# One hybrid decoder step on one core: k and v chunks ahead of q, and their rows turned by VectorE block transposes and DMAs

## What was changed

The chunks of a head come in the order k (0 to 3), v (4 to 11), q (12 to 15), gate, output. VectorE transposes k and v in blocks of 32 by 32, and DMAs put the blocks in place: k's in 16 DMAs inside SBUF, v's in four DMAs to a scratch in DRAM and two back. The decay of k is applied where its rows are rounded. The scores are all made behind chunk 17, and behind chunk 18 the product with the incoming states comes ahead of the product with v. The columns of `w_v` are permuted on the host so that v's blocks fall in order.

```diff
-EARLY = (4, 9)
+EARLY = (4, 16, 17)
...
-KS_AT = {17: (0, 1, 2), 18: (3, 4, 5), 19: (6, 7), 20: (8, 9), 21: (10, 11)}
+KR_AT = {9: 0, 10: 1, 11: 2, 12: 3}
+V_OUT, V_BACK = 16, 18
+KS_AT = {14: (0, 1, 2), 15: (3, 4, 5), 20: (6, 7, 8), 21: (9, 10, 11)}
...
+        k_pad = raws[:, 0:DKB * TP].rearrange("p (d n) -> p d n", d=DKB)
+        k_raw = k_pad[:, :, 0:T]
+
+        k_tr = raws[:, DKB * TP:2 * DKB * TP].rearrange("p (t n) -> p t n", t=TB)
+        v_tr = vt_yn[:, 0:DVB * TP].rearrange("p (t n) -> p t n", t=TB)
         gate = raws[:, 0:DVB * N].rearrange("p (d n) -> p d n", d=DVB)
...
+        def by_quarter(rows, quarter_first):
+
+            return rows.rearrange("p (a d e) -> p a d e" if quarter_first else "p (d a e) -> p a d e", a=4, d=DKB)
+
+        def rows_in(engine, dst, src, n, sem, b):
+
+            ms = 3 if b < 3 else 2
+            for a in range(4):
+                engine.dma_start(dst[32 * b:32 * b + 32, 0:ms, n * a:n * a + n],
+                                 src[32 * a:32 * a + 32, b:b + 4 * ms - 3:4, :]).then_inc(sem.sem, 16)
...
+                    if i in KR_AT:
+                        sp.wait_ge(k_bt.sem, k_bt.at(h))
+                        rows_in(sp, k_r, k_tr, DKB * 32, kr_in, KR_AT[i])
+                    if i == V_OUT:
+                        sp.wait_ge(p_dve.sem, p_dve.at(h, 6))
+                        for a in range(4):
+                            sp.dma_start(v_dram[:, :, P * a:P * a + P].rearrange("t p e -> p t e"),
+                                         v_tr[32 * a:32 * a + 32, :, :]).then_inc(vd_out.sem, 16)
+                    if i == V_BACK:
+                        sp.wait_ge(vd_out.sem, vd_out.at(h, vd_out.per))
+                        tiles = v_dram.rearrange("t p n -> (t p) n")
+                        sp.dma_start(v_r[:, 0:2, :], tiles[0:2 * P, :].rearrange("(m p) n -> p m n", m=2)).then_inc(vr_in.sem, 16)
+                        sp.dma_start(v_r[0:TP - 2 * P, 2, :], tiles[2 * P:TP, :]).then_inc(vr_in.sem, 16)
                     load_chunk(0, h, CPH, i, w_head[h, i])
-                    if i == 17:
-                        sp.wait_ge(kn_l.sem, kn_l.at(h, 3))
...
-                    if i == 4:
+                    if i == 16:
 
                         act.wait_ge(q_rot.sem, q_rot.at(h, 2))
                         act.copy(q_hi, q_raw).then_inc(q_h.sem, 1)
-                    if i == 8:
+                    if i == 4:
                         act.wait_ge(k_rot.sem, k_rot.at(h, 2))
                         act.copy(kt_hi, k_raw).then_inc(k_h.sem, 1)
-                    if 10 <= i <= 16 and i % 2 == 0:
-
-                        g = 4 + (i - 10) // 2
+                    if i == 9:
+                        act.wait_ge(kr_in.sem, kr_in.at(h, kr_in.per))
+                        act.wait_ge(tab_in.sem, h * 16 + 16)
+                        for m in range(3):
+                            rows = KEY[m][1]
+                            act.activation(by_quarter(k_hi[0:rows, m, :], False), by_quarter(k_r[0:rows, m, :], True), ACT.Identity,
+                                           scale=tab[0:rows, KD_AT + m:KD_AT + m + 1]).then_inc(kn_h.sem, 1)
+                    if i == 17:
+                        act.wait_ge(vr_in.sem, vr_in.at(h, vr_in.per))
+                        for m in range(3):
+                            rows = KEY[m][1]
+                            act.copy(v_hi[0:rows, m, :], v_r[0:rows, m, :]).then_inc(vn_h.sem, 1)
...
-                        act.copy(v_t[:, g - 4, :], bank_p[g % 2][:, 0:T]).then_inc(p_act.sem, 1)
...
+                        act.wait_ge(sc_done.sem, sc_done.at(h, 3))
+                        act.activation(gate[:, g - 8, :], bank_p[g % 2][:, 0:N], ACT.Silu).then_inc(p_act.sem, 1)
+                    if i == 18:
                         for m in range(3):
...
-
-
-                            rows = KEY[m][1]
-                            src = (bank_r[3][0:rows, 256 * m:256 * m + 256] if m < 2 else bank_r[4][0:rows, 0:256])
-                            act.wait_ge(kt_done.sem, kt_done.at(h, m + 1))
-                            act.copy(k_hi[0:rows, m, :], src).then_inc(kn_h.sem, 1)
-                    if i in (13, 14):
-                        for m in ((0, 1), (2,))[i - 13]:
...
-                    if i == 17:
-                        for m in range(3):
-                            rows = KEY[m][1]
-                            act.wait_ge(vt_done.sem, vt_done.at(h, m + 1))
-                            if m < 2:
-                                act.copy(vq[:, m, :], bank_r[m][:, :]).then_inc(vq_set.sem, 1)
-                            act.copy(v_hi[0:rows, m, :], bank_r[m][0:rows, :]).then_inc(vn_h.sem, 1)
...
-                        q_or_k(0, bank_p[0], q_raw, q_t, q_rot, CUT)
+                        q_or_k(0, bank_p[0], k_raw, k_t, k_rot, 0)
                     if i == 4:
                         dve.wait_ge(w_lu.sem, w_lu.at(h, 4))
+                        q_or_k(1, bank_p[1], k_raw, k_t, k_rot, 0)
+                        dve.wait_ge(k_rot.sem, k_rot.at(h, 2))
+                        dve.transpose(k_tr.rearrange("p t (d e) -> p d t e", d=DKB),
+                                      k_pad.rearrange("p d (t e) -> p d t e", e=32)).then_inc(k_bt.sem, 1)
+                    if i == 5:
+                        dve.wait_ge(k_h.sem, k_h.at(h))
+                        TT(kt_lo, k_raw, f(kt_hi), ALU.subtract).then_inc(k_l.sem, 1)
+                    if 6 <= i <= 12 and i % 2 == 0:
+
+                        d = (i - 6) // 2
+                        dve.wait_ge(w_lu.sem, w_lu.at(h, i))
+                        dve.transpose(v_tr[:, :, 32 * d:32 * d + 32],
+                                      bank_p[d % 2][:, 0:TP].rearrange("p (t e) -> p t e", e=32)).then_inc(p_dve.sem, 1)
+                    if i == 9:
+                        dve.wait_ge(tab_in.sem, h * 16 + 16)
+                        for m in range(3):
+                            rows = KEY[m][1]
+                            dve.wait_ge(kn_h.sem, kn_h.at(h, m + 1))
+                            for d in range(DKB):
+                                dve.scalar_tensor_tensor(by_quarter(k_lo[0:rows, m, :], False)[:, :, d], by_quarter(k_r[0:rows, m, :], True)[:, :, d],
+                                                         tab[0:rows, KD_AT + m:KD_AT + m + 1], by_quarter(f(k_hi[0:rows, m, :]), False)[:, :, d],
+                                                         ALU.mult, ALU.subtract).then_inc(kn_l.sem, 1)
+                    if i == 14:
+                        dve.wait_ge(w_lu.sem, w_lu.at(h, 14))
+                        q_or_k(0, bank_p[0], q_raw, q_t, q_rot, CUT)
+                    if i == 16:
+                        dve.wait_ge(w_lu.sem, w_lu.at(h, 16))
                         q_or_k(1, bank_p[1], q_raw, q_t, q_rot, CUT)
-
...
-                    if i == 9:
-                        dve.wait_ge(k_rot.sem, k_rot.at(h, 2))
-                        dec = tab[:, KD_AT:KD_AT + T].unsqueeze(1).to_broadcast([P, DKB, T])
-                        TT(k_dec, k_raw, dec, ALU.mult).then_inc(k_d.sem, 1)
-                    if i == 12:
+                    if i == 17:
                         for m in range(3):
                             rows = KEY[m][1]
-                            src = (bank_r[3][0:rows, 256 * m:256 * m + 256] if m < 2 else bank_r[4][0:rows, 0:256])
-
-                            dve.wait_ge(kn_h.sem, kn_h.at(h, max(m + 1, 2)))
-                            o, hi = k_lo[0:rows, m, :], f(k_hi[0:rows, m, :])
-                            TT(o, src, hi, ALU.subtract).then_inc(kn_l.sem, 1)
-                    if i in (13, 14):
-                        ms = ((0, 1), (2,))[i - 13]
+                            dve.wait_ge(vn_h.sem, vn_h.at(h, m + 1))
+                            TT(v_lo[0:rows, m, :], v_r[0:rows, m, :], f(v_hi[0:rows, m, :]), ALU.subtract).then_inc(vn_l.sem, 1)
+                    for ms in ((0, 1), (2,)) if i == 18 else ():
...
-                    if i == 10:
-
-                        pe.wait_ge(k_d.sem, k_d.at(h))
-
-                        pe.wait_ge(s_new.sem, s_new.at(h, 0))
-                        for m, (t0, rows) in enumerate(KEY):
-                            bank, c0 = (bank_r[3], 256 * m) if m < 2 else (bank_r[4], 0)
-                            for d in range(DKB):
-                                x = turn(bank[0:rows, c0 + P * d:c0 + P * d + P], k_dec[:, d, t0:t0 + rows])
-                            x.then_inc(kt_done.sem, 1)
-                    if i in (11, 13):
+                    if i == 17:
                         pe.wait_ge(q_l.sem, q_l.at(h))
                         pe.wait_ge(k_l.sem, k_l.at(h))
-                        for m in ((0, 1), (2,))[(i - 11) // 2]:
+                        pe.wait_ge(s_new.sem, s_new.at(h, 0))
+                        for m in range(3):
                             (t0, rows), (c0, n), bank = KEY[m], SC[m], bank_r[(1, 2, 0)[m]]
                             for d in range(DKB):
```

(166 more changed lines are left out.)

## What the kernel has to compute

```python
proj = h @ w_in                               # 2048 -> q 2048, k 2048, v 4096, g 4096
q, k, v, g = split(proj)                      # 8 heads, dk 256, dv 512
q = rotary(q, pos) * dk ** -0.5
k = rotary(k, pos)
# one chunk, with the incoming state S
scores = einsum('bhld,bhmd->bhlm', q, k) * dmask
out = einsum('bhlm,bhmv->bhlv', scores, v) + einsum('bhld,bhdv->bhlv', q, S) * q_decay
S_new = S * s_decay + einsum('bhmd,bhmv->bhdv', k * k_decay, v)
yn = group_norm(out)
mixer = (silu(g) * yn) @ w_out
```

## Baseline

| | |
|---|---|
| median time | 1681.27 us |
| profiled execution | 1679.0 us (span) |
| TensorE busy | 1660.5 us, 99% |
| VectorE busy | 1028.6 us, 61% |
| ScalarE busy | 607.6 us, 36% |
| mean granted TensorE clock | 0.996 of full |
| median landing of a weight chunk of a head | 4.2 us |

### One profiled run, no edit

One profiled execution on the slowest core, in us unless ns is written; L12 is line 12 of the kernel. 1 busy time (PEld: TensorE's weight loads), 2 busy tenths in 40 slices (PEclk: granted clock), 3 DMA queues, 4 the chain that ended last, 5 costly groups with the idle time before them and its releaser, 6 DMA issues.

```text
span 1679.0 us, 30207 instructions
## 1 busy us (share of the span) xinstructions
PE 1660.5 (99%) x11024; PEld 1598.1 (95%) x11024; DVE 1028.6 (61%) x1581; ACT 607.6 (36%) x863; POOL 170.8 (10%) x240
## 2 busy tenths in 40 slices
PE   9999999999999999999999999999999999999996
PEld 9989989989989999998998998999999999999995
DVE  5456556646646636655655664877766666666465
ACT  4333332333333333333333233543333434333333
POOL 1001100100100100100110110420100000000343
PEclk9999999999999999999999999999999999999998
DMA  8447737745854864864774774445754444444442
GB/s 340 152 147 263 265 127 258 281 142 199 302 168 163 283 214 157 288 238 148 263 264 126 260 280 132 138 142 166 256 168 147 142 147 153 138 151 141 150 149 100
DMA packets 97047, 325.25 MB, mean 194 GB/s; under 512 B 13168, under 2 KB 17904, under 8 KB 96960
## 3 DMA queue, kind: packets, MB, share of 16 engines
q1 hardware_dynamic: 76608, 248.71, 44.3%
q0 software_dynamic: 20352, 75.24, 13.2%
HBM read 275.53 MB, written 40.52 MB: 188 GB/s over the span
## 4 chain that ended last, share of the span: by engine, by line
PE 98%; ACT 1%; DVE 0%; DMA 0%; POOL 0%; issue 0%; SPq 0%; ACTq 0%; DVEq 0%; POOLq 0%
PE proj L1262 25%; PE proj L1267 25%; PE proj L1263 25%; PE proj L1422 4%; PE proj L1430 4%; PE proj L1423 4%; PE qs L1385 2%; PE side L1253 1%; PE side L1288 1%; PE side L1246 1%; PE side L1248 1%; PE side L1247 1%; PE qs L1246 0%; PE qs L1247 0%; PE qs L1248 0%; ACT residual L661 0%
## 5 line engine op out<-in xcount | busy, mean ns | idle before, releaser
L1262 PE MATMUL proj<-x_hi,w_hi 128*128 128x322 f32 (+2 forms) x2512 | 766.7, 316 | 0.1
L1263 PE MATMUL proj<-x_lo,w_hi 128*128 128x322 f32 (+2 forms) x2512 | 759.1, 313 | 0.0
L781 DVE TENSOR_TENSOR w_lo<-w_raw,w_hi 128x1024 fp32r<-128x1024 f32 x416 | 513.4, 1237 | 153.8 <-ACT w_hi L530 111.9
L530 ACT CAST w_hi<-w_raw 128x1024 fp32r<-128x1024 f32 x416 | 435.9, 1050 | 454.1 <-PE proj L1263 265.1
L1262 PEld LDWEIGHTS proj<-x_hi,w_hi 128*128 128x128 f32 x2512 | 473.8, 189 | 13.7 <-issue 11.1
L1263 PEld LDWEIGHTS proj<-x_lo,w_hi 128*128 128x128 f32 x2512 | 473.4, 188 | 0.4
L1267 PE MATMUL proj<-x_hi,w_lo 128*128 128x322 f32 (+2 forms) x2512 | 428.8, 313 | 0.3 <-DVE w_lo L781 0.3
L1267 PEld LDWEIGHTS proj<-x_hi,w_lo 128*128 128x128 f32 x2512 | 389.7, 189 | 0.5 <-DVE w_lo L781 0.5
L1422 PE MATMUL proj<-qk_or_z,w_hi 128*128 128x322 f32 x480 | 146.4, 316 | 0.2
L1423 PE MATMUL proj<-qk_or_z,w_hi 128*128 128x322 f32 x480 | 144.0, 311 | 0.0
L810 DVE SCALAR_TENSOR_TENSOR state_update<-state_update,state_decay_of_head,side 128x512 f32<-128x512 f32 x128 | 95.2, 744 | 14.4 <-PE side L1288 11.8
(11 more groups left out here) (207 smaller groups left out, 1303.4 us busy)
## 6 DMA issues: line engine op xcount, KB each, us to landing
w_raw<-w_head SPq DMA_DIRECT2D x256, 512.0 KB, 4.2
w_raw<-w_conv SPq DMA_DIRECT2D x128, 512.0 KB, 3.5
state_update<-s_in POOLq DMA_DIRECT2D x64, 512.0 KB, 7.3
s_out<-state_update POOLq DMA_DIRECT2D x64, 512.0 KB, 5.0
te_for_q_or_prompt_state<-s_in SPq DMA_DIRECT2D x32, 512.0 KB, 9.2
w_raw<-w_cout SPq DMA_DIRECT2D x32, 512.0 KB, 3.5
s_prompt<-te_for_q_or_prompt_state POOLq DMA_DIRECT2D x8, 512.0 KB, 3.6
head_table<-tables POOLq DMA_DIRECT2D x8, 441.0 KB, 5.2
```

The lines of the kernel that those rows point to most:

```text
L530: act.copy(w_hi[:, i % SPL, :], w_raw[:, i % RAW, :]).then_inc(w_h.sem, 1)
L781: TT(w_lo[:, i % SPL, :], w_raw[:, i % RAW, :], f(w_hi[:, i % SPL, :]), ALU.subtract).then_inc(w_l.sem, 1)
L1262: mm(bank[:, 0:n], wh[:, k, :], rhs_h(k), start=(first and k == 0), stop=False)
L1263: x = mm(bank[:, 0:n], wh[:, k, :], rhs_l(k), start=False, stop=False)
```

## On the chip

New time over old: 0.9898, so faster.

The changed kernel takes 1664.36 us (median of four runs, 1663.97 to 1665.46) against 1681.19 us before: a ratio of 0.9898, with a 95% interval from 0.9884 to 0.9912. That is 16.8 us less. The profiled execution has a span of 1663.9 us (1679.0 before); it took 1665.46 us, 1.1 us over the median of its four, and the spans differ by 15.1 us only.

What follows compares the result with a forecast made beforehand. TensorE was taken to bound the kernel end to end (chain 98% TensorE). Transposes leaving its stream save 14.5 us over eight heads, two seams about 1 us; nearly all arrives: 1666 us, between 1661 and 1675.

Steps and rivals of the forecast that it cites:

- The cause: In TensorE's stream: only what leaves it counts, with no new wait; 18 transposes per head leave, 1.81 us per head.
- the turns' price: TensorE's transposes per head: six of k hold it 0.58 us, twelve of v 1.23 us; 14.5 us over eight heads.
- two places where side work no longer begins: Two seams between projection and side work on TensorE go as well, an estimate of 1 us in all.
- q between chunk 15 and the scores: Tightest new place: q's last half after chunk 15, scores after chunk 17; 4 to 5 us of work fits about 7.5.
- The room of the trips: DMA trips of k and v: several landings of some 4 us each, against two to four chunks of room.
- The other side: Rows of k or v land late, ScalarE holds w_hi, TensorE stands about 3 us per head: 1690 us; slower 0.10.

## Review

### Why the forecast held, and which step of it did not

The forecast was 1666 us, from 1661 to 1675; the kernel takes 1664.36 us.

**The cause.** The change is faster because 18 transposes per head, the turns of k and v, no longer stand in TensorE's stream. With 18 turns of a constant tile per head given back to TensorE, and everything else as changed, the kernel took 1679.65 us against 1680.96 us before, so all but 1.3 us of the gain was gone. With each turn done twice in the kernel before it took 1696.76 us, 15.8 us more. The rival, that the new order of the chunks or the copies spared on ScalarE bring the gain, would have kept the first of these near 1665 us.

**The sum.** The forecast took the turns' price from the start of the first to the start of what follows the last, 0.58 and 1.23 us per head, 14.5 us in all, and added 1 us for two places where side work no longer begins. The total came within 2 us, but in part by luck: the turns were priced too low, and the places were the wrong source for the rest. The period of a head, from the start of one matmul to its start in the next head, fell by 2.05 us, from 134.34 to 132.29. With the 18 turns given back it rose again by 1.92 us. With 18 more turns in the kernel before, and no new place, it rose by 1.99 us. That is 0.11 us for a turn, over 15 us in all, and leaves nothing for the places.

TensorE's timeline before shows what the distance from start to start leaves out. Six turns together last 0.82 us and one lasts 0.27, so they start 0.11 us apart. The projection step behind them starts only 0.03 us after the last turn, and the step after that 0.23 us later (318.87 and 319.10), where about 0.155 us is usual. The extra 0.08 us of that step are most of the price of the last turn, and no cost of the place.

```profile
318.29 0.82 PE L1253 MATMUL side<-constants,qk_raw_or_gate 128*128 128x128 f32 x6
...
318.84 0.27 PE L1253 MATMUL side<-constants,qk_raw_or_gate 128*80 128x128 f32 x1
318.87 0.40 PE L1262 MATMUL proj<-x_hi,w_hi 128*128 128x336 f32 x1
319.10 0.32 PE L1263 MATMUL proj<-x_lo,w_hi 128*128 128x336 f32 x1
```

The remaining 0.13 us per head, about 1 us in all, come with the rest of the change. The traces show a difference of that size at the start of chunk 9 (a chunk is one load of 512 KB of weights). Before, ScalarE rounds k ahead of the rounded weights of that chunk (w_hi), which are ready at 310.70 us, and TensorE starts the chunk late, at 310.76: from the third-last step of chunk 8 to the second of chunk 9 it takes 0.77 us (310.25 to 311.02). After, it takes 0.63 us (308.08 to 308.71). No run changes this alone. ScalarE and TensorE before, then TensorE after:

```profile
308.99 0.76 ACT L580 CAST qk_or_z<-qk_raw_or_gate 128x672 fp32r<-128x672 f32 x1 [6.21 <-DVE qk_raw_or_gate L861]
309.65 1.05 ACT L530 CAST w_hi<-w_raw 128x1024 fp32r<-128x1024 f32 x1
...
310.25 0.63 PE L1267 MATMUL proj<-x_hi,w_lo 128*128 128x336 f32 x3
310.76 0.42 PE L1262 MATMUL proj<-x_hi,w_hi 128*128 128x336 f32 x1
311.02 0.32 PE L1263 MATMUL proj<-x_lo,w_hi 128*128 128x336 f32 x1
```

```profile
308.08 0.64 PE L1303 MATMUL proj<-x_hi,w_lo 128*128 128x336 f32 x3
308.56 0.32 PE L1298 MATMUL proj<-x_hi,w_hi 128*128 128x336 f32 x1
308.71 0.32 PE L1299 MATMUL proj<-x_lo,w_hi 128*128 128x336 f32 x1
```

The Trainium skill, "TensorE: Matmul & The Clock Gate", Part 4: PE-mode transpose, gives about 275 ns for a 128x128 transpose of bf16 within one kernel. The trace agrees on the duration of one, here of fp32 (272 ns median before), but in a row they start 0.11 us apart. By durations the sum would have been 18 x 0.272 x 8 = 39 us, more than twice what was measured.

**q between chunk 15 and the scores.** The last half of q is ready after chunk 15 and the scores want it after chunk 17; the forecast gave this work of VectorE and ScalarE 4 to 5 us of 7.5. In the trace after, the last half of the rotation starts at 334.16 us, q's remainder (q_lo) ends at 337.49 and the weight remainder behind it at 338.62; the scores start at 341.07. This step was right, 4.5 us for all, in a room of 7.1 us (333.96, when TensorE passes to chunk 16, to 341.07).

**The room of the trips.** The forecast priced the trips of k and v by DMAs at several landings of some 4 us each, against two to four chunks of room, some 7.5 to 15 us. For k that price was wrong, and the kernel was lucky to be inside the room. With the new DMAs issued two chunks later the kernel took 1719.35 us; with each of them made twice, 1743.06 us. What was left out is the time in which the queue issues. VectorE has turned k's blocks at 292.23 us. In the changed kernel's timeline of the DMA queue the 16 transfers of k then run back to back, with only weight loads between, from 292.26 to 304.84 us:

```profile
292.26 2.70 SPq L330 DMA_DIRECT2D y_fold_or_k_rows<-qk_raw_or_gate  x4
295.22 0.37 SPq L340 DMA_DIRECT2D w_raw<-w_head  x1
295.64 2.51 SPq L330 DMA_DIRECT2D y_fold_or_k_rows<-qk_raw_or_gate  x4
298.42 0.37 SPq L340 DMA_DIRECT2D w_raw<-w_head  x1
298.84 2.52 SPq L330 DMA_DIRECT2D y_fold_or_k_rows<-qk_raw_or_gate  x4
301.62 0.38 SPq L340 DMA_DIRECT2D w_raw<-w_head  x1
302.05 2.79 SPq L330 DMA_DIRECT2D y_fold_or_k_rows<-qk_raw_or_gate  x4
```

The last lands some 4 us later, so the trip takes 16.7 us, of which 12.6 us are issue. ScalarE, in its timeline of the same kernel, waits for it with the rounded rows of k (k_hi) ahead of the w_hi of chunk 10, in this head and the next:

```profile
308.97 1.31 ACT L622 ACTIVATE k_hi<-y_fold_or_k_rows,head_table 128x256 fp32r<-128x256 f32 x3 [3.99 <-DMA y_fold_or_k_rows<-qk_raw_or_gate]
310.18 1.04 ACT L566 CAST w_hi<-w_raw 128x1024 fp32r<-128x1024 f32 x1
...
441.98 1.31 ACT L622 ACTIVATE k_hi<-y_fold_or_k_rows,head_table 128x256 fp32r<-128x256 f32 x3 [4.73 <-DMA y_fold_or_k_rows<-qk_raw_or_gate]
443.19 1.98 ACT L566 CAST w_hi<-w_raw 128x1024 fp32r<-128x1024 f32 x2
```

That w_hi is ready at 311.22 us and TensorE starts chunk 10 at 312.29: 1.07 us of room. In the next head it is ready at about 444.2 and wanted at 444.55, 0.3 us, the least of the eight heads. In the first head there are 2.8 us, the most (44.85 against 47.66). v's trip did have the room: issued two chunks later, it makes ScalarE wait 0.2 us in all.

**The other side.** The forecast's strongest rival was this path: rows that land late hold ScalarE, ScalarE holds the next w_hi, and TensorE stands about 3 us per head, for 1690 us. With the rows two chunks later, the period of a head is (1071.8 - 91.9)/7 = 139.99 us, 7.70 us over the changed kernel. In the first head TensorE waits 1.4 us; in the other seven it waits 37.7 us, 5.4 us each. In the chunk behind such a wait it loses about 2.2 us more at half the clock (5.89 us in place of 3.73), together 7.6 us. So the rival was named rightly, and it was nearer and dearer than it was priced. Its reason was not the main one: it had the rows late behind the weight loads, but the three loads between the groups take 1.1 of the 12.6 us of issue.

### What to carry to other kernels

Where one engine is busy 99% of the span, an operation taken out of its stream is worth the distance between two starts in a row of its kind, here 0.11 us. The distance from the first start to the start of what follows leaves out most of the last one, whose price shows in the step behind it; the durations of single matmuls overstate the price by more than twice. When the work goes to small DMAs instead, count the time in which the queue issues them, one after another, before the landing of the last: here 16 transfers of 16 to 24 KB kept the queue for 12.6 us with the weight loads between, and left 0.3 to 2.8 us ahead of a wait. A gain that shows no wait in the trace may still stand beside one: measure the room by moving the work later, not only by the absence of waits.

### What the runs showed of the hardware

- A DMA of a k block takes 0.60 us of the issuing queue (median of 128; 0.59 at the least), one of 512 KB of weights 0.34 us (median of 256). The smaller transfer, in shorter pieces (96 runs of 256 bytes against 128 rows of 4 KB in the kernel's text) and inside SBUF, is the dearer to issue; which of these makes it so, no run here shows. The Trainium skill, "DMA: Bandwidth & Descriptors", Rules for kernel authors, says that issuing from several engines brings no bandwidth and only saves issue time. Issue time is what was short here; no run here issues k's blocks from a second engine.
- With k's rows two chunks later, TensorE was granted half its clock (1.2 GHz) in the 4 us after a wait of 5.5 us, and the chunk behind the wait took 5.89 us in place of 3.73. A wait of 1.4 us in the first head of the same run had no such cost: the granted clock is 1.00 from 46 to 52 us, and the chunk behind it took 3.76 us (47.73 to 51.49).
- fp32 transposes by TensorE last 0.27 us each and start 0.11 us apart in a row; 144 more of them made the kernel 15.8 us longer, 0.11 us each.
